# Re-ordering the prefix steps of a hybrid attention/mLSTM block kernel on eight cores

## The diff under test

All edits but the renaming of `ab` are in the prefix loop.

1. `square_x` writes its unread output into `aoT[g % 2]`, a buffer that only the main loop uses, instead of `h_sb[g % 2]` (up to chunk 35), and waits for the square before last instead of for the transposes. The wait for the transposes goes to `head`, which overwrites `h_sb`.
2. `ab` has two buffers. `cumsum`, `turn_ab` (PE), `alpha`, `running_max` (DVE) work on tile t, the one projected in the same step, at the end of the step; before, they worked on tile s+1 = t-1 at the beginning of the next one. `log_f(t)` moves from the end of ACT's step to behind the second `evict_kt`.
3. `head(2*nx)` and `head(2*nx+1)` stand around the two convolutions: the first ahead of conv 2, as before, but with no `running_max` ahead of it, the second behind `alpha` and `silu(t, 2)`, ahead of a `state`. `conv(t, 3)` moves ahead of `log_w` and no longer stands behind `silu(t, 2)`.
4. `state_in` and `state` of the odd chunk move to the beginning of the next step (`state_in(2*s-1)`), those of the even chunk to the end.
5. SP loads the first four `later` pieces before the loop, then each step the piece four further on. So a piece is asked for right after the one in its buffer has been cast. POOL casts one piece early in the step and one at its end.

```diff
                 def square_x(g):
                     e.wait_ge(x_in[g % 3], 16 * (g // 3 + 1))
-                    if g >= 2:
+                    if g >= 4:
+                        e.wait_ge(x_rs, g - 3)
+                    if g < 2 * NP + 4:
+                        junk = aoT[g % 2][:].rearrange("p a b -> p (a b)")
+                        if g >= 2:
+                            e.wait_ge(x_ssq, g - 1)
+                    else:
+                        junk = h_sb[g % 2][:]
                         b, u = at["hT", g - 2]
                         e.wait_ge(full[b], u + 1)
...
                 def head(g):
                     e.wait_ge(x_rs, g + 1)
+                    if 2 <= g < 2 * NP + 4:
+                        b, u = at["hT", g - 2]
+                        e.wait_ge(full[b], u + 1)
```

## The program it belongs to

```python
h = rmsnorm(x, norm_pre_mix)
proj = h @ w_in
# aq, ak, av, mq, mk, mv, mo, mi, mf, gates = split(proj)
attn_out = sliding_window_attention(rope(aq), rope(ak), av, attn_sinks)
mqk  = silu(causal_depthwise_conv([mq, mk], conv_w, conv_b))      # width 4
cell = mlstm_chunkwise(mq, mk, mv, mi + b_igate, mf + b_fgate)    # chunks of 128
# per chunk: b = cumsum(log_sigmoid(f)); g = b[-1]
#   m_new = max(g + m, max(g - b + i)); C, n decayed by exp(g + m - m_new)
x = x + rmsnorm(merged @ w_out, norm_post_mix)                    # gated branches
gate, up = split(rmsnorm(x, norm_pre_ffn) @ w_ffn_in)
x = x + rmsnorm((silu(gate) * up) @ w_ffn_out, norm_post_ffn)
```

## Where the time went without the edit

| | us |
|---|---|
| median of 3 runs | 2550.74 |
| lowest and highest of them | 2398.19, 2573.3 |
| the profiled execution, its time | 2396.26 |
| its span on the slowest core (core 7) | 2394.4 |
| spans of the eight cores | 2388.7 to 2394.4 |
| of it, the prefix loop until the main loop's first matmul | 383.8 |

### Its profile

The page is one execution under the profiler, slowest core; times in us unless marked ns, Lnnn a source line. Parts: engine busy times, 40 slices in busy tenths (PEclk is TensorE's granted clock), DMA queues, the critical chain, the costliest instruction groups (busy, mean ns, idle before and its releaser), DMA issues. The chain is left out here.

```text
span 2394.4 us, 44921 instructions; the slowest of 8 cores (2388.7 to 2394.4 us)
## 1 busy us (share of the span) xinstructions
PE 2078.5 (87%) x13801; PEld 1189.9 (50%) x13801; DVE 988.9 (41%) x2455; ACT 840.8 (35%) x1907; POOL 948.1 (40%) x1342
## 2 busy tenths in 40 slices
PE   2666664799999999999999839699999999999998
PEld 1333342566666666666666614244444444444443
DVE  3554454666666666666665312121222121212121
ACT  2554433444444444444444322122222222212111
POOL 3555546766555565655556432110111111110102
PEclk7777777899999999999999969799999999999999
DMA  6333333111111111111011179730202021211101
GB/s 177 106 110 123 112 91 99 38 56 56 56 56 56 56 56 56 55 52 50 30 38 46 45 155 153 114 97 18 88 19 88 28 79 36 71 45 62 44 27 53
DMA packets 77543, 167.50 MB, mean 70 GB/s; under 512 B 8192, under 2 KB 36352, under 8 KB 77184
## 3 DMA queue, kind: packets, MB, share of 16 engines
q1 hardware_dynamic: 51440, 147.32, 19.6%
q0 software_dynamic: 25872, 17.30, 5.6%
HBM read 148.35 MB, written 33.55 MB: 76 GB/s over the span
## 5 line engine op out<-in xcount | busy, mean ns | idle before, releaser
L1762 PE MATMUL PS<-f_h2T,f_Wfi 128*128 128x512 bf16 x2816 | 617.0, 380 | 4.0 <-DMA f_Wfi<-w_fi 2.6
L1762 PEld LDWEIGHTS PS<-f_h2T,f_Wfi 128*128 128x128 bf16 x2816 | 274.8, 98 | 332.5 <-issue 9.6
L287 PE MATMUL PS<-hT,Wi 128*128 128x256 bf16 (+1 forms) x2816 | 351.1, 278 | 0.6 <-DVE Wi L979 0.5
L1805 PE MATMUL PS<-f_Wfo,f_actT 128*128 128x512 bf16 x1408 | 311.4, 383 | 18.7 <-DMA f_Wfo<-w_fo 18.7
L287 PE MATMUL PS<-Wi,hT 128*128 128x512 bf16 (+2 forms) x1800 | 316.0, 321 | 2.2 <-ACT hT L740 1.0
L1876 DVE TENSOR_TENSOR f_actT<-f_sg,PS 128x512 bf16<-128x512 bf16 x176 | 120.6, 686 | 456.1 <-PE PS L1762 412.2
L287 PEld LDWEIGHTS PS<-hT,Wi 128*128 128x128 bf16 x2816 | 276.5, 100 | 58.3 <-issue 7.2
L1805 PEld LDWEIGHTS PS<-f_Wfo,f_actT 128*128 128x128 bf16 x1408 | 138.2, 98 | 190.6 <-issue 27.4
L1839 ACT ACTIVATE f_sg<-PS 128x512 bf16<-128x512 f32 x176 | 104.3, 596 | 363.8 <-PE PS L1762 362.3
L287 PEld LDWEIGHTS PS<-Wi,hT 128*128 128x128 bf16 x1800 | 141.5, 101 | 132.0 <-issue 41.9
L1887 DVE SCALAR_TENSOR_TENSOR f_r<-PS,f_yst,f_gains 128x512 f32<-128x512 f32 x64 | 45.1, 746 | 308.5 <-POOL f_yst L1727 308.5
(11 more groups left out here) (168 smaller groups left out, 3014.1 us busy)
## 6 DMA issues: line engine op xcount, KB each, us to landing
xb<-xp SPq DMA_DIRECT2D x32, 512.0 KB, 4.2
xb<-xm SPq DMA_DIRECT2D x32, 512.0 KB, 4.0
xr<-xm SPq DMA_DIRECT2D x32, 512.0 KB, 4.8
out<-xr SPq DMA_DIRECT2D x32, 512.0 KB, 2.8
f_xh<-out SPq DMA_DIRECT2D x32, 512.0 KB, 6.5
f_xr<-out SPq DMA_DIRECT2D x32, 512.0 KB, 4.3
out<-f_xr SPq DMA_DIRECT2D x32, 512.0 KB, 2.7
f_Wfi<-w_fi POOLq DMA_DIRECT2D x22, 512.0 KB, 27.4
```

Of the source, the lines that this page charges most:

```text
L287: ins = e.matmul(out_ap, lhsT=l, rhs=r, start=(i == 0), stop=(i == n - 1))
L1762: ins = e.matmul(RING[u % NR], lhsT=l, rhs=r, start=(i == 0), stop=(i == n - 1))
L1805: ins = e.matmul(RING[u % NR], lhsT=actT[:, jb, c * 128:(c + 1) * 128], rhs=Wfo[:, jb, nh * 512:(nh + 1) * 512], start=(jb == 0), stop=(jb ...
```

## Measured

The edit saved 4.5% of the run time.

The changed kernel takes 2289.06 us (median of four runs, 2287.88 to 2291.39), and the ratio to the kernel before is 0.9546, 95% interval 0.9523 to 0.9569: 4.5% faster, by 0.0454 x 2398 = 109 us. Some runs of the kernel before were disturbed (its median here is 2474.62), and the ratio rests on the undisturbed ones. The forecast was 2303.6 us with a range of 2278 to 2365.

A forecast was written before the change was run, and what follows sets the result against it. The prediction took a circle of waits in the prefix loop as the bound, with no engine full. Fifteen steps of 13.8 us gave -84.7 and the t = 16 stretch -8.0: 2396.3 became 2303.6 us, range 2278 to 2365.

The forecast's parts named there:

- the 4.5 us of `turn_ab`: Prefix step: DVE's wait for `turn_ab`, 4.5 us a step, goes to nothing with the gates in their own step.
- the 1.6 of the cumsum: Prefix step: DVE's wait for the cumsum before `alpha`, 1.6 us, goes because both convolutions cover it.
- the 4.9 to the head: Prefix step: PE's wait for the second h, 4.9 us a step, goes because the second head is made earlier.
- PE at the clock of before needs 12.8 + 1.0 = 13.8 us: Prefix step: PE's need at the old mean clock plus its own waits, 13.8 us, taken as the new step length.
- The start-up waits for DMA and stays: Prefix before `alpha(0)` at 47.1 us: it waits for DMA, so nothing changes there.
- The stretch of t = 16: From `alpha(15)` to the main loop's first matmul: 45.0 us becomes 37, so -8, bounds -12 and -3.
- Rival A: Prefix step: DVE is the bound at 12.5 us, as a denser PE may keep 2.4 GHz; 2284 us; chance 0.22.
- rival B: Prefix step: a circle through ACT and POOL, 11.2 us and eight hand-overs, takes 15.5 us; 2329 us; chance 0.10.
- Rivals C and D: Prefix: PE at half clock, 17.5 us a step, 2362 us, chance 0.13; with new waits, 20.5, 2409 us, 0.05.
- Tanh 0.3: Prefix step on DVE: some wait for the tanh may come back if ACT is late, taken as 0.3 us.
- Wait for `decay` 0.4: Prefix step: DVE's early `to_spread` newly waits for `decay` on ACT, 0 to 1 us, taken as 0.4.
- DVE beside POOL +0.3: Prefix step: DVE slows as more of the shorter step runs beside POOL, +0.3 us, in 4x1 operations and heads.

The follow-up runs named there:

- run 3: Changed kernel with cumsum, `turn_ab`, `alpha` and running maximum back at the start of the next step, `log_f` still early: 2307.15 us, ratio 0.9617.
- run 6: Kernel before with only the second head moved ahead of silu 2 and the squares' output elsewhere: 2411.69 us, ratio 1.0063.
- run 9: Changed kernel with the first operation of each prefix convolution on ACT instead of DVE: 2276.60 us, ratio 0.9508.
- runs 10 and 11: Changed kernel: first, no weight casts in steps 8 to 11, made later, 2306.66 us; second, ACT's first square ahead of the evictions, 2282.94 us.
- Runs 4 and 5: Changed kernel: first, second head back at the end of DVE's step, 2347.71 us; second, silu 2 back between the convolutions, `alpha` behind both, 2343.55 us.
- runs 1 and 2: Changed kernel: first, squares' output back in `h_sb`, 2284.76 us, ratio 0.9534; second, SP's load order of before, ratio 0.9554.

## Afterwards

### Why the prediction was right, and where it missed

- **The mechanism** held: the circle of h, `turn_ab`, running maximum and convolutions bound the kernel, and all three waits went. *Which part takes which wait* was told too simply. I gave the 4.5 us of `turn_ab` and the 1.6 of the cumsum to the gates' place; run 3 puts the gates back and the wait for `turn_ab` is 16.5/14 = 1.2 us. And I gave the 4.9 to the head; run 6 has the head alone and gains nothing. The links are in one circle. Runs 3 to 5 show that the head and silu 2 behind conv 3 are each needed for about half of the gain, and the gates' place for a sixth; that the early `log_f` is needed as well is argued from run 6.
- **"PE at the clock of before needs 12.8 + 1.0 = 13.8 us"**, and to take that for the step, is the step that failed. Measured: 12.96 a step, with the clock at 0.91 and PE busy for 147.4/14 = 10.5 us. PE's need was too high at full clock as well, 11.3 forecast and 9.4 to 9.6 busy: the short work, put at 3.1 us (the sum given for it makes 3.3), is what 8.2 leave of that, 1.2 to 1.4. At full clock PE isn't full; only its `turn_ab` and `turn_h` are links of circle P. In steps at 0.87 it adds 0.6 or 1.5 us, by mqk 3 or by `turn_ab` and `turn_h`. Why the clock is full in some steps and not in others isn't shown.
- **"The start-up waits for DMA and stays"** failed too: `alpha(1)` is 7.2 us earlier. `alpha(0)` runs at 39.50 instead of 47.1, since `log_f` and the cumsum of tile 0 now belong to the step before, while the DMA is awaited; in run 3, with the gates' sum back, it is at 46.7.
- **The stretch of t = 16**: -8 forecast, -5.3 measured, within its bounds. First main-loop matmul: near 291 forecast, 277.2 measured.
- **The sum of the misses**, measured less forecast: 14 steps of 12.96 and not 13.8, -11.7; `alpha(0)`, -7.6; the first step 16.5 and not 13.8, +2.7; t = 16, +2.7; behind it, -1.4. Together -15.3, which is 2288.3 - 2303.6.
- **Rival A** had the number, 12.5, nearer: full-clock steps are 12.2 to 12.5. DVE's convolutions are on the path (run 9), but DVE has 10.2 us of work and waits 0.9 in such a step, and it waits for rstd in runs 10 and 11 as well. That the number was near is luck. What closes the 12.3 are two circles that share the convolutions, one much like **rival B's** (through the cast and the rstd, but by `exp_w` and `weigh_v` and not by the tanh). B was priced 3 us too long: its 11.2 us of work don't wait at eight hand-overs up to 15.5.
- **The clock**, said to lie in 0.7 to 0.9, is 0.91. Rivals C and D fell with it, but what D named, mqk 3 late for conv 3 at the low clock, is there in the steps of 12.9 us. Runs 4 and 5 show what they were about: with a wait back in the loop the clock is 0.78 and 0.73, and the period about 4 us longer, more than the wait itself.
- **Small terms.** Tanh 0.3: measured 0. Wait for `decay` 0.4: 3.5/14 = 0.25. DVE beside POOL +0.3: DVE's busy time rose from 141.07/14 = 10.08 to 144.21/14 = 10.30, +0.2. *SP and weights* and the squares' output at nothing: runs 1 and 2 agree.

Groups by form of the kernel after, 56 to 237.5 us, for the last term:

```profile
L1089 DVE SCALAR_TENSOR_TENSOR cacc<-PS,convw_s,cacc 128x256 f32<-128x256 f32 x84 | 40.6, 483 | 9.1 <-DVE cacc L1087 0.5
...
L1000 DVE TENSOR_SCALAR h_sb<-xb,xrs 128x1024 bf16<-128x1024 f32 x28 | 31.0, 1108 | 6.5 <-POOL xrs L1380 6.3
...
L1064 DVE TENSOR_TENSOR mst<-hp 4x1 f32<-4x1 f32 x28 | 5.0, 177 | 2.9
```

The size was near, its makeup not: I expected it in the 4x1 operations, and the one on `mst` fell from 305 ns to 177. The three 4x1 operations of the running maximum together went from 20.3 to 16.7 us in 14 steps, while the heads went from 22.7 to 31.0 and the silus from 11.8 to 14.7. A head's mean is 1108 ns, where one at 121.45 us takes 750. The convolutions' three multiply-adds, which read PSUM, have a mean of 483 ns before and after, and in run 10 with the casts and without them. The Trainium skill (GPSIMD Engine Reference, section Key points) puts the contention with GpSimd on VectorE's instructions in a 2-port mode or with two SBUF inputs. The multiply-adds have only one input in SBUF, and their 483 ns agree.

### What to carry to other kernels

When no engine is full, list the circles of waits and price each by its rows; a circle broken in one place only hands its wait to the next link (run 6: 64 us from h to `log_f`), and two circles of one length hide each other: at full clock opening one gives nothing, and only its rows show that the other then holds the step. Cost PE in such a loop at both clocks and ask which the new spacing will give, since a wait in the loop may cost its length and, through the clock, more (runs 4 and 5). Load each engine by a known amount to see who has slack; two runs told more than the busy shares (81, 79 and 81% for PE, DVE and POOL from 56 to 237.5 us), namely how much of an added microsecond arrives: 0.8 on DVE and 0.4 on PE.

### What the runs showed of the hardware

- Transposes through PE follow the granted clock like projections: eight of them of 128x128 bf16 take 0.61 to 0.62 us at a clock of 1.00 and 1.03 at half, and the `turn_ab` of the same steps 1.03 and 1.73. I had counted on it from the earlier trace rows; that a step of 12.3 us becomes 13.86 through these few alone I had not expected.
- DVE's contention with POOL costs most in the large SBUF-to-SBUF instructions: the head takes 0.75 us at 121.45, where POOL begins only at 121.75, and 1.04 at 127.70, beside a cast; with casts its mean is 1298 ns and without 881 (run 10). Not every overlap costs DVE time: in the kernel before a head at 206.12 took 0.75 us amid a cast, and the cast took 3.65 us instead of the 3.19 of the earlier trace rows. Silu 3 takes 0.75 at 122.63, beside `weigh_v`, but silu 2 only 0.43 beside a cast.
- A table load on ACT took 1.28 us, and the next ACTIVATE began 0.01 us behind it: nothing beyond those 1.28 us is paid.

```profile
131.10 1.28 ACT L793 ACT_TABLE_LOAD   x1 [0.52 <-DVE cacc L1089]
132.39 0.42 ACT L793 ACTIVATE ctanh<-cacc 128x256 bf16<-128x256 f32 x1
```
